# A two-layer encoder on one core: the work area begins 128 bytes further on

### What is the reference?

```python
for layer in range(DEPTH):
    if layer % 2 == 0:
        m = attn_conv_mixer(x, *mixer_params[layer], cos_a, sin_a)
    else:
        m = retention_mixer(x, *mixer_params[layer], cos_r, sin_r)
    x = layer_norm(DEEPNORM_ALPHA * x + m, *mix_norms[layer])
    x = layer_norm(DEEPNORM_ALPHA * x + swiglu(x, *ffn_params[layer]), *ffn_norms[layer])

def swiglu(x, w_gate, w_up, w_down):
    return (jax.nn.silu(x @ w_gate) * (x @ w_up)) @ w_down
```

### Which lines change?

The address at which the work area begins was rounded up to a multiple of 128, which fell at 0 modulo 256; now it is rounded up to 128 modulo 256. All tiles that are placed at an offset from `work` move with it. The weights, x, the small constants and all instructions stay as they are.

```diff
-        top[0] = -(-top[0] // P) * P
+        top[0] = -(-(top[0] - P) // (2 * P)) * 2 * P + P
         work = top[0]
```

### What did one profiled run look like?

How to read it: one execution, slowest core, us unless ns; L and a number is a source line. 1 busy time by engine, 2 the same in 40 slices (tenths; PEclk the granted TensorE clock), 3 DMA queues, 4 the chain that set the end, 5 groups by cost and what they waited for, 6 DMA issues and landing times.

```text
span 1370.0 us, 19687 instructions
## 1 busy us (share of the span) xinstructions
PE 1352.6 (99%) x7923; PEld 1192.8 (87%) x7923; DVE 906.7 (66%) x1162; ACT 525.0 (38%) x670; POOL 166.2 (12%) x152
## 2 busy tenths in 40 slices
PE   8999999999999999999999999999999999999997
PEld 7887878999999888898888888888889999998885
DVE  5899957998988433566354544544279888874336
ACT  3468834534343222333242323333145344342221
POOL 4011113111111000151102020000041111100001
PEclk9999999999999999999999999999999999999999
DMA  6210013233332422132221212231322332332221
GB/s 223 62 62 1 32 62 100 86 120 96 108 106 92 154 93 92 62 109 91 65 88 61 92 61 93 63 122 62 96 89 93 101 114 92 122 124 99 102 77 62
DMA packets 84041, 124.30 MB, mean 91 GB/s; under 512 B 2704, under 2 KB 61328, under 8 KB 83984
## 3 DMA queue, kind: packets, MB, share of 16 engines
q1 hardware_dynamic: 83984, 123.49, 27.6%
HBM read 121.39 MB, written 2.10 MB: 90 GB/s over the span
## 4 chain that ended last, share of the span: by engine, by line
PE 91%; DVE 5%; POOL 1%; ACT 1%; issue 1%; DMA 0%; SPq 0%; DVEq 0%; ACTq 0%
PE ps L1541 23%; PE ps L1543 23%; PE ps L1542 23%; PE ps L1619 20%; DVE acc L1047 2%; POOL w_lo L406 1%; PE ps L1792 1%; PE ps L1554 1%; PE ps L1977 1%; DVE w_lo L406 0%; DMA x_tok<-in_x 0%; ACT w_hi L402 0%; PE ps L1747 0%; PE ps L1746 0%; DVE x_tok L1287 0%
## 5 line engine op out<-in xcount | busy, mean ns | idle before, releaser
L406 DVE TENSOR_TENSOR w_lo<-raw,w_hi 128x2048 fp32r<-128x2048 f32 x62 | 142.1, 2291 | 265.6 <-ACT w_hi L402 265.5
L1541 PE MATMUL ps<-xT_hi,w_hi 128*128 128x256 f32 (+1 forms) x992 | 302.0, 304 | 0.5 <-POOL w_lo L406 0.5
L1542 PE MATMUL ps<-xT_lo,w_hi 128*128 128x256 f32 (+1 forms) x992 | 301.1, 304 | 0.0
L1543 PE MATMUL ps<-xT_hi,w_lo 128*128 128x256 f32 (+1 forms) x992 | 301.0, 303 | 0.0
L402 ACT ACTIVATE w_hi<-raw 128x2048 fp32r<-128x2048 f32 x68 | 130.1, 1914 | 312.7 <-PE ps L1619 157.1
L1541 PEld LDWEIGHTS ps<-xT_hi,w_hi 128*128 128x128 f32 x992 | 189.5, 191 | 8.6 <-POOL w_lo L406 1.1
L1543 PEld LDWEIGHTS ps<-xT_hi,w_lo 128*128 128x128 f32 x992 | 189.5, 191 | 7.6
L1542 PEld LDWEIGHTS ps<-xT_lo,w_hi 128*128 128x128 f32 x992 | 189.3, 191 | 7.5
L1542 PE MATMUL ps<-mix_lo,sum_hi 128*128 128x256 f32 x456 | 129.0, 283 | 0.0
L1543 PE MATMUL ps<-mix_hi,sum_lo 128*128 128x256 f32 x456 | 129.0, 283 | 0.0
L1541 PE MATMUL ps<-mix_hi,sum_hi 128*128 128x256 f32 x456 | 128.8, 282 | 0.0
(11 more groups left out here) (214 smaller groups left out, 2439.6 us busy)
## 6 DMA issues: line engine op xcount, KB each, us to landing
raw<-in_l_w_in SPq DMA_DIRECT2D x30, 1024.0 KB, 5.1
raw<-in_l_ffn_w_gate SPq DMA_DIRECT2D x22, 1024.0 KB, 5.3
raw<-in_l_ffn_w_up SPq DMA_DIRECT2D x22, 1024.0 KB, 5.3
raw<-in_l_ffn_w_down SPq DMA_DIRECT2D x22, 1024.0 KB, 4.9
raw<-in_l_w_out SPq DMA_DIRECT2D x12, 1024.0 KB, 5.1
x_tok<-in_x SPq DMA_DIRECT2D x4, 512.0 KB, 6.8
out<-x_tok SPq DMA_DIRECT2D x8, 256.0 KB, 2.1
raw<-in_l_w_in SPq DMA_DIRECT2D x2, 512.0 KB, 5.2
```

The source lines that it names most:

```text
L406: eng.tensor_tensor(w_lo[ch.s][:], raw[ch.s][:], f32(w_hi[ch.s][:]), ALU.subtract)\
L1541: nc.tensor.matmul(dst, a[0], b[0], start=start, stop=False)
L1542: nc.tensor.matmul(dst, a[0], b[1], start=False, stop=False)
L1543: return nc.tensor.matmul(dst, a[1], b[0], start=False, stop=stop)
```

### What were the times without the change?

| | |
|---|---|
| median of 3 runs | 1372.83 us (1372.6 to 1372.93) |
| the profiled execution, its span | 1371.8 us, 1370.0 us |
| TensorE busy, share of the span | 1352.6 us, 99% |
| VectorE, ScalarE, GpSimd busy | 66%, 38%, 12% |
| TensorE's share of the chain of waits | 91% |
| granted clock, mean | 0.998 |
| 128x512 matmul on catT, low weights, x64 | 394 ns |
| 128x512 matmul of probT and v_parts, x96 | 394 to 406 ns |
| 128x512 matmul of k_hi and q_pair, x32 | 393 ns |
| VectorE, xT_lo 128x512 (outside the work area) | 686 ns |
| VectorE, rv_lo 128x512 (in the work area) | 689 ns |

### Faster or slower?

Faster: a run takes 0.55% less time than it did.

The kernel after takes 1365.23 us (median of 6 runs, 1363.76 to 1366.51), the kernel before 1372.71 us beside it (6 runs, 1371.96 to 1373.94). The ratio is 0.9945, with a 95% interval of 0.9933 to 0.9957: 0.55% faster, about 7.5 us. The profiled execution took 1364.91 us, with a span of 1363.1 us and a mean granted clock of 0.998, as before.

What follows compares the result with a forecast made beforehand. TensorE was taken to bound the kernel; savings of 6.3 us on h, 2.1 on yT, 1.1 on catT and 0.6 on v_parts with probT made about 10 us, so 1362.8 us, between 1360.0 and 1371.5.

Steps and rivals of the forecast that it cites:

- TensorE sets the time: Whole kernel: TensorE is busy for 99% of the span and carries 91% of the chain of waits.
- The step that carried the forecast: 128x512 matmuls before the change: both tiles at one phase 389 ns, differing phases 395 and 394, so about 6 ns more.
- The group that seemed to speak against it: k_hi with q_pair, 393 ns, both at 0: the stretches cost 6 ns, not alignment; time stays 1372.8 us; within 0.2% 0.17.
- h was put at 6.3 us: Matmuls on h: 3 x 352 at 6 ns each were to save 6.3 us.
- yT at 2.1: Matmuls on yT: 3 x 128 at 5 to 6 ns each were to save 2.1 us.
- catT at 1.1: Matmuls on catT: 3 x 64 at 6 ns each were to save 1.1 us.
- The 6 ns: Claimed extra time of a matmul whose moving and stationary tiles differ in address modulo 256, about 6 ns.
- The term of v_parts with probT: Products of v_parts with probT: 96 matmuls at 6 ns each were to save 0.6 us.
- a mixed pair: One matmul with its moving tile at 128 and stationary tile at 0 modulo 256, claimed to cost about 6 ns more.

### Why was the prediction right, and where it was too large?

**The main cause.** The phase of a tile is its start address modulo 256. Matmuls of 512 columns whose moving tile (the weights) and stationary tile (h, yT, catT) lay 128 bytes apart in phase followed each other every 232.4 ns on average; with equal phases they follow every 226.8. The change made the phases equal in the two feed-forward down projections and in both mixers' output projections, 1,632 matmuls on the engine that is busy for 99% of the span. Cut at the same matmuls, the traces show 0.7 us less in the stretch with layer 0's mixer output, 2.9 and 2.8 in the stretches with the down projections, and 1.8 on the retention's output: 8.2 us.

That it is the difference of the phases, and not the new address, is shown by moving the other side. With weights, x and work area all at 0 modulo 256 the kernel took 1366.76 us, and a matmul on h had a mean of 389 ns. With the work area exactly where the change puts it, but weights and x at 0, it took 1372.62 us, and the same matmul had 394 ns.

**What bounds the kernel.** That TensorE sets the time, so that each nanosecond of its pace counts, held: of the 8.2 us gained in its stretches 7.6 are left at the end. The time from the first matmul on catT to the end fell from 1370.0 - 180.1 = 1189.9 us to 1363.1 - 180.8 = 1182.3 us. The tail behind the last matmul grew by 0.4 us and the second layer's gate and up products by 0.2.

**Reading the cost from groups that already differed.** The step that carried the forecast was to compare groups of one shape in the kernel before by where their two tiles lie: weights on xT (both at 128) 389 ns, rv on sT (both at 0) 389, weights on h and yT (mixed) 395 and 394. It held: after the change these are 389 and 390 ns. The group that seemed to speak against it, k_hi with q_pair at 393 ns with both tiles at 0, need not be an exception: the products of probT and v_parts beside it in the attention loop were mixed. It fell to 391 ns, although its own two tiles moved together, and with weights, x and probT moved to 0 too it had 391 again when the work area stood at 0 and 393 when it stood at 128. So it goes with the difference between the two sides, though both of its tiles lie on one side; that its neighbours are the way is argued and not isolated, and k_lo with q_pair in the same loop had 394 ns in all four kernels.

**The sum.** The forecast was about 10 us, 1362.8 us, and the kernel measured 1365.23, 7.5 us less than before. Every term was somewhat too large: h was put at 6.3 us and gave 5.6 to 5.7, yT at 2.1 and gave 1.8, catT at 1.1 and gave about 0.9 from its first to its last matmul, of which the stretch around it kept 0.7. The 6 ns were the difference between means and between starts over a few matmuls; over hundreds of starts it is 232.4 - 226.8 = 5.6 ns. The term of v_parts with probT, put at 0.6 us, gave next to nothing: from the first to the last of these products it took 178.6 - 109.6 = 69.0 us before and 179.3 - 110.4 = 68.9 us after, and the means of two of their groups fell only from 394 and 395 to 391 and 393 ns, while the third went from 406 to 407. That stage interleaves them with transposes and convolution taps at other phases, so equal phases within one product don't make an unmixed stretch; this reason, too, is argued. The rest of the miss is what was given back, 0.6 us.

**The pair as the unit.** The forecast spoke of "a mixed pair" that costs 6 ns. That was wrong in detail. With the low part of h alone moved to the other phase, two of every six matmuls were mixed, and the six went at 232.5 ns on average, the four matched ones slowed too; the one run of that kernel took 1370.44 us, about as much above 1365.23 as if all of h were mixed. With every second pair of h's rows moved, stretches of 48 matched matmuls at 226.6 ns alternated with stretches of 48 mixed ones at 232.5, and the one run took 1367.46 us. For the change itself both readings give the same number, since it cured whole projections.

**What TensorE reads.** In the trace of the kernel after, the next tile's weight load of about 0.19 us runs while the columns of the current matmul are moving: one begins at 894.93 us, beside the matmul that begins at 894.92. The Trainium skill, "TensorE: Matmul & The Clock Gate", section "Step-by-step: what each phase is for", says that the engine reads the moving operand and the weights through two independent read ports. The runs here differ from that: by the phase of one stream against the other the pace changes from 226.8 to 232.4 ns, so the two don't behave as wholly independent. The same section gives about 216 ns from start to start for 512 columns; the quickest stretches here, in float32r with a new weight load for each matmul, have 226.6. Where the two streams meet was not isolated.

### What carries over to other kernels?

In a kernel bound by TensorE that loads new weights for each 512-column matmul in float32r, place the tiles that meet in one matmul, and those of the matmuls around it, at the same phase (start address modulo 256 bytes); of the two tried, 0 and 128, it doesn't matter which. The 256-column products here always had their two tiles on one side, so they don't test this: with the work area 64 bytes from the weights' phase they were even slightly quicker, 226.6 us against 227.9 in layer 1's gate and up products, and that whole kernel took 1365.66 us, as good as equal phases. Before trusting such a change, compare groups of one shape by the places of their two tiles: two classes of means a few nanoseconds apart show the cost, and the starts in the timeline give its true size. One operand of three at the wrong phase in a tight loop can cost as much as all of them: with only the low part of h moved the last projection took 123.1 us, as with all of h.

### What did the runs show of the hardware?

- 128x512 matmuls in float32r follow each other every 226.6 to 227 ns with equal phases modulo 256 and on average every 232.4 to 232.5 ns with phases 128 apart, where single steps within a chunk vary from 228 to 241 ns; the two equal choices (0 and 0, 128 and 128) are alike, and so are the two unequal ones.
- 64 bytes apart costs part of it in 512-column matmuls: the last projection took 121.4 us, against 120.3 with equal phases and 123.1 at 128 apart.
- Two mixed matmuls among six slow all six (232.5 ns on average); after a mixed stretch the quick pace is back within about two matmuls.
